# Full-width weighted sums in neighbourhood attention, with the state-key products and the first weight splits moved

### Which function is being tuned?

```python
def step(S, inp):                                  # gated delta rule, one chunk
    q_dec, k_dec, u, w, qk, g_last = inp
    v_new = u - w @ S                              # uses the keys times the state
    o = q_dec @ S + qk @ v_new
    S = S * g_last + k_dec.T @ v_new
    return S, o

def one_row(r):                                    # attention of one grid row, per head
    r0 = clip(r - 4, 0, 16 - 8)                    # a band of 8 rows
    s = q_row @ k_band.T * 64 ** -0.5 + bias       # masked to 16 columns
    p = softmax(s)
    return p @ v_band

def first_block(x, ...):
    h = layer_norm(x) @ w_in
    o_gdn = gdn_mixer(...)                         # both directions of step()
    o_na = rms_norm(neighborhood_attention(q, k, v, rpb), na_norm_g)
    mix = concatenate([o_gdn, o_na]) @ w_out
    x = layer_norm(ALPHA * x + mix)
    ...                                            # feed-forward part
```

### What does the change do?

The weighted sum of a head pair becomes one matmul of 128x128 per two band rows instead of two of 64 columns, and its result takes 128 columns per pair. ScalarE's square and VectorE's normalising product read the two diagonal blocks, in two instructions each. The normalised values go to a block-diagonal tile, cleared once, and the fold becomes one matmul per pair instead of two. Apart from that, the state-key products of both directions are issued at the end of slot 6, instead of one before and one after the level product of slot 7; the splits of the first output-projection units are issued in the last slot of the stage; and the first half of the residual is loaded at the end of the mixer's transfers, once all scores have been read.

```diff
--- before.py
+++ after.py
@@ -1055,7 +1055,7 @@
         n_zsq = Region(slots_at[0], slots_at[1]).take("n_zsq", [P, NP, GRID])
         n_last = Region(slots_at[3], slots_at[3] + 8 * UNIT)
         n_vx = [n_last.take(f"n_vx{j}", [P, NP * P]) for j in range(2)]
-        n_z = n_last.take("n_z", [P, NP, GRID])
+        n_z = n_last.take("n_z", [P, NP, P])
         n_small = n_last.take("n_small", [P, 8, NP])
         N_MAX, N_MAX2, N_NEG, N_SUM, N_INV, N_INV2, N_SS, N_R = range(8)
 
@@ -1186,10 +1186,6 @@
                     nc.tensor.matmul(o, g_S[d][:, h, :], g_qd[d][:, h, :], start=True, stop=False)
                     last = nc.tensor.matmul(o, g_vn[d][:, h, :], g_qk[d][:, m % 2, h, :], start=False, stop=True)
                 last.then_inc(gs["o"], 1)
-
-            def state_keys(n, d):
-                pe.wait_ge(gs["S"], once(n, d))
-                heads(gbank(d, 0), g_kT[:, :, toks(chunk_of(n, d))], g_S[d]).then_inc(gs["kS"], 1)
 
             def step_turned(n, d):
                 pe.wait_ge(gs["A"], once(n, d))
@@ -1215,8 +1211,6 @@
                 if s == 0 and n == TC:
                     step_out(m, 1)
                     step_out(m, 0)
-                if s == 7 and n >= 0:
-                    state_keys(n, 0)
                 if 1 <= s <= 12 and s % 2 and n >= 0:
                     for d in range(2):
                         pe.wait_ge(gs["Dt"], level(n, d, l - 1))
@@ -1236,8 +1230,10 @@
                             half_heads(gbank(d, 2), g_D[d], g_gu[d], l, 1 - d).then_inc(gs["X"], 1)
                     if l == NL - 1:
                         last_level(2, g_D, g_gu, lambda d: d, gs["X"])
-                if s == 7 and n >= 0:
-                    state_keys(n, 1)
+                if s == 6 and n >= 0:
+                    for d in range(2):
+                        pe.wait_ge(gs["S"], once(n, d))
+                        heads(gbank(d, 0), g_kT[:, :, toks(chunk_of(n, d))], g_S[d]).then_inc(gs["kS"], 1)
                 if s == 8 and n >= 0:
                     for d in range(2):
                         c = toks(chunk_of(n, d))
@@ -1433,8 +1429,8 @@
                 return [(0, BAND, r0, dr0)]
             return [(GRID, BAND, r0, dr0), (0, GRID, r0 + KR - 1, dr0 + KR - 1)]
 
-        def out_heads():
-            return ps[:, 7, 0:NP * GRID].rearrange("p (c x) -> p c x", c=NP)
+        def diagonals(t, width):
+            return [(slice(GRID * j, GRID * j + GRID), t[GRID * j:GRID * j + GRID, :, width * j:width * (j + 1)]) for j in range(2)]
 
         def na_pe(pe):
             def score(k, c):
@@ -1468,11 +1464,7 @@
                         v = n_vx[i % 2][:, c * P:(c + 1) * P]
                     else:
                         v = n_v[:, (r0 + 1) // 2 + t - 1, c * P:(c + 1) * P]
-
-                    for j in range(2):
-                        part = slice(GRID * j, GRID * j + GRID)
-                        last = nc.tensor.matmul(ps[part, 7, c * GRID:(c + 1) * GRID], n_pt[c][:, t, part], v[:, part], start=(t == 0),
-                                                stop=(t == KR // 2 - 1))
+                    last = nc.tensor.matmul(ps[:, 7, c * P:(c + 1) * P], n_pt[c][:, t, :], v, start=(t == 0), stop=(t == KR // 2 - 1))
                 last.then_inc(na["av"], 1)
 
             pe.wait_ge(nb_done, 1)
@@ -1497,10 +1489,7 @@
                     if p == 11:
                         pe.wait_ge(na["z"], k + 1)
                         for c in range(NP):
-                            for j in range(2):
-                                part = slice(GRID * j, GRID * j + GRID)
-                                last = nc.tensor.matmul(ps[part, 7, c * GRID:(c + 1) * GRID], n_z[part, c, :], const("fold")[part, :],
-                                                        start=True, stop=True)
+                            last = nc.tensor.matmul(ps[:, 7, c * GRID:(c + 1) * GRID], n_z[:, c, :], const("fold"), start=True, stop=True)
                         last.then_inc(na["f"], 1)
                 yield
 
@@ -1535,7 +1524,9 @@
                         turned(k, 3)
                     if p == 9:
                         act.wait_ge(na["av"], NP * k + NP)
-                        nc.scalar.activation(n_zsq[:, :, :], out_heads(), ACT.Square).then_inc(na["sq"], 1)
+                        for j, (part, block) in enumerate(diagonals(ps[:, 7, :].rearrange("p (c x) -> p c x", c=NP), GRID)):
+                            ins = nc.scalar.activation(n_zsq[part, :, :], block, ACT.Square)
+                        ins.then_inc(na["sq"], 1)
                     if p == 10:
                         act.wait_ge(na["ss"], k + 1)
                         nc.scalar.activation(n_small[:, N_R, :], n_small[:, N_SS, :], ACT.Ln, bias=param("eps6"), scale=1.0 / GRID)\
@@ -1567,6 +1558,7 @@
                                                          accum_out=n_small[:, N_MAX + j, c:c + 1])
                 ins.then_inc(na["m"], 1)
 
+            nc.vector.memset(n_z[:, :, :], 0.0).then_inc(n_zero, 1)
             for i in range(GDN_STEPS):
                 for k, p in na_rows(i):
                     if p < 4:
@@ -1593,8 +1585,13 @@
                         dve.wait_ge(na_comb, k + 1)
                         if k:
                             dve.wait_ge(na["f"], k)
-                        inv = n_small[:, N_INV2, :].unsqueeze(2).to_broadcast([P, NP, GRID])
-                        nc.vector.tensor_tensor(n_z[:, :, :], out_heads(), inv, ALU.mult).then_inc(na["z"], 1)
+                        else:
+                            dve.wait_ge(n_zero, 2)
+                        out = ps[:, 7, :].rearrange("p (c x) -> p c x", c=NP)
+                        for j, (part, block) in enumerate(diagonals(n_z, GRID)):
+                            inv = n_small[part, N_INV2, :].unsqueeze(2).to_broadcast([GRID, NP, GRID])
+                            ins = nc.vector.tensor_tensor(block, out[part, :, GRID * j:GRID * j + GRID], inv, ALU.mult)
+                        ins.then_inc(na["z"], 1)
                 yield
 
         na_odd, na_inv2, na_comb = sem("na_odd"), sem("na_inv2"), sem("na_comb")
@@ -1661,6 +1658,8 @@
                     act.wait_ge(n_copied, X_IN + 16 * len(HELD))
                     act.wait_ge(na["of"], NP * 3)
                     mix1_hi(act, 0, (0, 1, 2, 3))
+                    split_act(act, ahead1[0])
+                    split_act(act, ahead1[1])
                 yield
 
         def gout_dve(dve):
@@ -1670,6 +1669,7 @@
                         out_norm(dve, i)
                 if s == 13 and n == TC - 1:
                     mix1_lo(dve, 0, (0, 1, 2, 3))
+                    split_dve(dve, ahead1[0])
                 yield
 
 
@@ -1700,8 +1700,7 @@
 
         def end1_act(act):
             out_sq(act, 5, 2 * TC - 1)
-            for u in ahead1:
-                split_act(act, u)
+            split_act(act, ahead1[2])
             out_sq(act, 6, 2 * TC - 1)
             out_rs(act, 5, SUM_BANKS[5])
             out_sq(act, 7, 2 * TC)
@@ -1709,8 +1708,8 @@
             mix1_hi(act, 0, (4, 5, 6, 7))
 
         def end1_dve(dve):
-            for u in ahead1:
-                split_dve(dve, u)
+            split_dve(dve, ahead1[1])
+            split_dve(dve, ahead1[2])
             out_norm(dve, 5)
             mix1_lo(dve, 0, (4, 5, 6, 7))
 
@@ -1807,6 +1806,9 @@
                             sp.wait_ge(gs["kt"], 2 * n + 2)
                             sp.wait_ge(na["of"], RO.index(2 * c + 1) + 1)
                             sp.dma_start(g_kT[:, :, toks(c)], n_of[:, HELD[c], :, :]).then_inc(n_copied, 16)
+            sp.wait_ge(na["s"], NP * ROWS)
+            sp.wait_ge(na["m"], NP * ROWS)
+            residual_sp(sp, 0)
 
         def residual_sp(sp, h):
             sp.dma_start(tokens(h), g["x1"][:, :, h * HALF:(h + 1) * HALF]).then_inc(x_landed[h], 16)
@@ -3123,7 +3125,6 @@
             sp.wait_ge(na["av"], NP * ROWS)
             for u in order[FIRST1:FIRST1 + SLOTS]:
                 if u.z == 0:
-                    residual_sp(sp, 0)
                     sp.wait_ge(na["of"], ROWS)
                 load_sp(sp, u)
             residual_sp(sp, 1)
```

### What did one profiled run look like?

The page is one execution under the profiler, slowest core; times in us unless marked ns, Lnnn a source line. Parts: engine busy times, 40 slices in busy tenths (PEclk is TensorE's granted clock), DMA queues, the critical chain, the costliest instruction groups (busy, mean ns, idle before and its releaser), DMA issues.

```text
span 3819.0 us, 50386 instructions
## 1 busy us (share of the span) xinstructions
PE 3771.0 (99%) x21074; PEld 3038.9 (80%) x21074; DVE 2194.3 (57%) x3336; ACT 1561.6 (41%) x2494; POOL 17.1 (0%) x34
## 2 busy tenths in 40 slices
PE   8999999999999999999999999999999999999998
PEld 5777777778888878888888889888787778788887
DVE  5631888866434658746578655266555256555333
ACT  5441555544333534445444433333334233334333
POOL 0000000000000000000000000000000000000000
PEclk9999999999999999999999999999999999999999
DMA  5122000042422222222222322222222222223222
GB/s 194 45 71 58 13 8 16 27 145 90 122 95 95 92 89 78 88 93 90 94 78 78 100 93 90 89 83 83 83 94 90 92 87 84 78 94 116 94 95 87
DMA packets 113976, 323.63 MB, mean 85 GB/s; under 512 B 27016, under 2 KB 34136, under 8 KB 113752
## 3 DMA queue, kind: packets, MB, share of 16 engines
q1 hardware_dynamic: 111512, 314.91, 25.2%
q0 software_dynamic: 2240, 5.51, 0.7%
HBM read 303.86 MB, written 18.06 MB: 84 GB/s over the span
## 4 chain that ended last, share of the span: by engine, by line
PE 95%; DVE 3%; ACT 1%; issue 1%; DMA 0%; SPq 0%; DVEq 0%; ACTq 0%
PE ps L314 53%; PE ps L292 28%; PE ps L1155 2%; PE ps L1448 1%; PE ps L728 1%; PE ps L1161 1%; PE ps L2593 1%; PE ps L928 1%; PE ps L1474 1%; PE ps L2028 1%; DVE n_s L1566 1%; PE ps L1456 1%; ACT n_s L1510 0%; PE ps L1254 0%; PE ps L424 0%
## 5 line engine op out<-in xcount | busy, mean ns | idle before, releaser
L314 PE MATMUL ps<-a,w_hi 128*128 128x512 f32 (+1 forms) x6064 | 1843.1, 389 | 3.6 <-issue 1.9
L314 PEld LDWEIGHTS ps<-a,w_hi 128*128 128x128 f32 x6064 | 1110.9, 188 | 265.0 <-issue 16.4
L314 PE MATMUL ps<-a,w_lo 128*128 128x512 f32 (+1 forms) x3032 | 1147.9, 385 | 0.0
L263 DVE TENSOR_TENSOR w_lo<-w_raw,w_hi 128x1024 fp32r<-128x1024 f32 x539 | 657.8, 1221 | 412.8 <-ACT w_hi L258 410.0
L258 ACT ACTIVATE w_hi<-w_raw 128x1024 fp32r<-128x1024 f32 x539 | 563.6, 1050 | 518.9 <-DMA w_raw<-in_w_mlp 324.3
L314 PEld LDWEIGHTS ps<-a,w_lo 128*128 128x128 f32 x3032 | 563.1, 188 | 120.2
L292 PE MATMUL ps<-h_hi,w_hi 128*128 128x512 f32 x1536 | 489.6, 400 | 0.0
L292 PE MATMUL ps<-h_hi,w_lo 128*128 128x512 f32 x1536 | 480.8, 395 | 0.0
L292 PE MATMUL ps<-h_lo,w_hi 128*128 128x512 f32 x1536 | 480.3, 394 | 0.0
L359 DVE TENSOR_TENSOR h_lo<-u_sq,h_hi 128x512 fp32r<-128x512 f32 x192 | 132.9, 692 | 469.7 <-ACT h_hi L349 469.7
L364 DVE TENSOR_TENSOR xT<-xT,ps 128x1024 f32<-128x1024 f32 x192 | 234.1, 1219 | 255.7 <-PE ps L292 254.8
(11 more groups left out here) (366 smaller groups left out, 3044.5 us busy)
## 6 DMA issues: line engine op xcount, KB each, us to landing
w_raw<-in_w_mlp SPq DMA_DIRECT2D x384, 512.0 KB, 3.4
w_raw<-in_w_in SPq DMA_DIRECT2D x107, 512.0 KB, 3.4
w_raw<-in_w_out SPq DMA_DIRECT2D x48, 512.0 KB, 3.4
xT<-in_x SPq DMA_DIRECT2D x8, 512.0 KB, 8.7
x<-xT SPq DMA_DIRECT2D x2, 2048.0 KB, 8.3
xT<-x SPq DMA_DIRECT2D x2, 2048.0 KB, 11.8
rpb_rows<-in_rpb SPq DMA_DIRECT2D x1, 3810.0 KB
z<-staged SPq DMA_DIRECT2D x4, 512.0 KB, 3.9
```

The costliest lines, as they stand in the source:

```text
L263: nc.vector.tensor_tensor(w_lo[u.z][:, :], w_raw[u.z][:, :], w_hi[u.z][:, :].bitcast(F32), ALU.subtract).then_inc(w_split[u.z], 1)
L314: last = nc.tensor.matmul(ps[:, bank, 0:t1 - t0], w[:, k * P:(k + 1) * P], a[:, h, low, k, t0:t1], start=(i_k == 0 and i == 0), stop=(i_k ...
```

### How long did it take before?

| | |
|---|---|
| time, median of 3 runs | 3819.2 us (3818.99 to 3820.81) |
| profiled execution, own time | 3820.81 us |
| its span | 3819.0 us |
| TensorE busy | 3771.0 us (99%), granted clock 0.998 |
| VectorE busy | 2194.3 us (57%) |
| ScalarE busy | 1561.6 us (41%) |
| mixer stage, 385 to 783 us: TensorE / VectorE / ScalarE busy | 377.39 / 323.00 / 216.66 us |

### What was expected?

The prediction took the mixer stage, some 398 us, as one in which TensorE issues almost without a gap. Its terms, 19 - 1.6 - 1.6 - 1 = +15 us, gave 3834 us, range 3825 to 3842.

### What happened to the run time?

The kernel now needs 0.65% more time.

| | before | changed |
|---|---|---|
| time, median of 4 runs each | 3820.0 us | 3845.0 us |
| profiled execution, own time | 3820.81 us | 3843.8 us |
| its span | 3819.0 us | 3842.0 us |
| TensorE busy / records | 3771.0 us / 21074 | 3796.8 us / 20434 |
| VectorE busy | 2194.3 us | 2202.8 us |

The ratio is 1.0065 with a 95% interval of 1.0048 to 1.0083: the changed kernel is slower by 25 us. TensorE issues 640 records fewer and is busy 25.8 us longer.

The account below looks back on a forecast made before the run.

Parts of the forecast that it names:

- its three gains: Savings taken off: 1.6 us for the fold, 1.6 us for the moved state-key products, 1 us before the output projection.
- Its main term: Mixer stage: the wide weighted sum costs 3 x 0.7 + 0.3 = 2.4 us per chunk, 19 us in eight.
- Each of the 32 weighted-sum steps grows by about 0.7 us: TensorE, mixer stage: 1.08 us per step becomes 1.79 us, as L1155's 8 matmuls of that shape take; 22.7 us in all.
- Of four steps in a chunk one is partly hidden: The fourth step's score matmul ends 0.42 us before VectorE reads it, so only 0.3 us of that step gets through.
- The fold has half the matmuls and gains 0.1 us: TensorE's fold, 0.64 us, may become 0.45 to 0.9 us; taken as 0.1 us gained each, 1.6 us in all.
- The state-key products fill a wait of 0.46 us: Moved ahead of a score matmul waiting for VectorE; VectorE's order runs later, so 0.2 us kept per chunk, 1.6 us.
- The doubled square beside longer TensorE work costs little: ScalarE's second square in the mixer stage stands beside longer TensorE work and costs little; no figure given.
- Earlier splits and an earlier residual gain up to 1 us before the projection: They attack the 1.13 us before the output projection, at most 1 us.
- The strongest way to the other side: VectorE and ScalarE set the pace at weighted-sum ends; key products win back 7 us, fold and projection 2.6; 3815 us; chance of faster 0.05.

### Why was the prediction right in direction and too low in size?

The prediction was 3834 us, range 3825 to 3842, against a measured 3845.0: slower as forecast, by 25 us instead of 15. The steps that failed are its three gains: it took off 1.6 us for the wider fold, 1.6 us for the moved state-key products and 1 us for the earlier splits and residual, 4.2 us in all, and none of them showed in the time. Its main term, 19 us for the wide sum, was about right: with the wide sum and the reads of the diagonal blocks as the only changes, the profiled span was 17.8 us longer than before, and the median 21 us. All the other parts together then added 5.2 us in the spans (4 us in the medians) where 4.2 us had been taken off; 1.6 of the 5.2 us are a stretch at the lower clock in the profiled execution.

The main cause of the outcome is the wide weighted sum. Doing the two wanted 64x64 blocks of a head pair in one 128x128 matmul, instead of two 64-column matmuls on different halves of the array, lengthened a weighted-sum step from 1.08 us (32 records) to 1.78 or 1.98 us (16 records), on an engine that was busy for 377 of the stage's 398 us. With the wide sum as the only change of TensorE's work, a chunk (one step of the delta rule with its two attention rows) took 50.55 us instead of 48.31 and the kernel 3841.1 us instead of 3820.2; with the wide sum alone undone, a chunk took 48.87 us instead of 51.00 and the kernel 3830.2 us instead of 3845.0.

The steps of the prediction, one by one:

- *Each of the 32 weighted-sum steps grows by about 0.7 us, read from a matmul group of the same shape.* Right for the step: 1.78 us where nothing changes the tile shape (the part of the array that a matmul uses, 64*64 or 128*128 in the trace) in front. What was missed is the change of tile shape: the wide sum behind a level product (a small 64*64 product of the delta rule) takes 1.98 us, and the score matmul behind it takes 0.86 us where it took 1.05. One boundary of 0.19 us is gained in every step and, in half of them, one is lost. The Trainium skill, page "TensorEngine Tiling (Array Packing)", section Theoretical Speedup, gives up to 2x for a small dimension of at most 64; here 1.78 / 1.08 is 1.65, and behind a 64*64 product 1.98 / 1.08 is 1.83. Its section Key Properties says that a change of tiling mode drains the engine; the trace fits, with 0.19 us at each boundary.
- *Of four steps in a chunk one is partly hidden, so 2.4 us per chunk.* Near in number, but in part by luck. Undoing the sum gave back 2.13 us. Yet no step is hidden in the changed kernel: all four are on the chain, and what keeps the sum below four times 0.7 us is in part the score matmul behind each, which is 0.19 us shorter.
- *The fold has half the matmuls and gains 0.1 us.* Wrong in sign: 0.64 us became 0.85 us. A matmul with 64 streaming columns takes here about as long as one with 128: 0.85 us for 8 records is 0.106 us per record, and the sum's 1.78 us for 16 is 0.111. The sum's pace could be that of its streaming columns, as a score matmul of 512 takes 0.86 us and a quarter of that is 0.215 us, close to the 0.223 us of two records; for the fold's 64 columns the same reckoning gives half of what it takes. Both load 128 weight columns for each matmul, so for the fold a pace set by the weight load fits; no run took the load away. The Trainium skill, "TensorE: Matmul & The Clock Gate", section LDWEIGHTS, puts a load at the number of weight columns over 1.2 in ns, 107 ns for 128; the trace's 0.106 us per record agrees.
- *The state-key products fill a wait of 0.46 us, of which 0.2 us stay.* Not borne out. They do fill it, but the score matmul behind them is later, VectorE's transposes and level mask stand behind its read of the scores, and a later level product waits 0.42 us for the mask. With fold and key products both in their old form a chunk was 0.46 us shorter, while two later chunks, in which the output norm runs beside, were 0.36 us longer. Of the 0.46 us the fold on the chain accounts for 0.21, which leaves about 0.25 us as the cost of the key products; that is an estimate, as no run put them back alone.
- *The doubled square beside longer TensorE work costs little.* Right: with only the doubled reads left, of ScalarE and VectorE both, a chunk took 48.40 us against 48.31, and the kernel 3822.3 us against 3820.2.
- *Earlier splits and an earlier residual gain up to 1 us before the projection.* Wrong in sign: from the last fold to the first projection matmul it took 6.7 us instead of 4.1. Of these 2.6 us, 0.7 came without the two moves: with only the doubled reads, and with these and the wide sum, it took 4.8 us. The other 1.9 us are the moves'. The residual's 2 MB went out 2.7 us ahead of the weights, which landed 8.1 us after their issue, and the splits that wait for them stood ahead of the last evictions (copies of results out of TensorE's accumulation memory) in ScalarE's and VectorE's order. Either move undone gave back 1.6 to 1.8 us of this.

In the spans of the two profiles the difference is 23.0 us: 20.5 us up to the last fold (the prediction had 16 for the chunks; they grew by 2.7 us each at first, by 1.8 us where the output norm runs beside them, and one by 4.3 us, of which 1.6 are the lower clock), 2.6 us from there to the projection (the prediction had -1), and nothing behind it. The strongest way to the other side that was named, 3815 us if under 0.2 us of each step survives, did not occur: all four steps of a chunk are on the chain.

### What carries over to other kernels?

Here, where only the diagonal blocks of a product are wanted and TensorE is the engine on the chain, two column tiles side by side (1.08 us) beat one full matmul with half the instructions (1.78 us): counting matmuls is no measure, time per step by tile shape is. Halving the streaming columns under full-width weights gained next to nothing here (0.106 against 0.111 us per record), so such a matmul is better priced from a row with the same weights. Before a split or a load is moved ahead, look at what stands behind it in the same engine's order and what is in the queue ahead of its data: the engine that waited here for weights landing 8.1 us after their issue held up the evictions behind them.

### What did the runs show of the hardware that was not expected?

The granted clock fell for a few microseconds in some executions, in the middle of a stage in which TensorE hardly rests. Windows of the changed kernel (us, busy us and count by engine, granted clock, DMA share, GB/s):

```profile
567.00:570.00 3.00, 2.58 (x62) 2.40 (x59) 2.97 (x10) 1.14 (x4) 0.00 (x0) 1.00 0.19 44
570.00:573.00 3.00, 3.00 (x26) 2.94 (x23) 2.03 (x8) 2.15 (x7) 0.00 (x0) 0.51 0.02 5
```

A clock of 0.51 is the lower of the two levels, 1.2 GHz. It came right after a level product's wait of 0.42 us for VectorE, and the chunk took 1.6 us longer than its neighbours (52.58 us from one group of products of the last slot to the next, against 51.00). The same wait in the chunk before was followed by no drop. Two more profiles have one drop each in the chunks, of about 7 us, and each follows the wait of the same level product, of 0.70 us there: with the narrow weighted sum (52.62 us, about 3.3 us too long) and with the splits put back (54.74 us, against 51.55 for the same chunk in the kernel with the residual put back). That last kernel has the wait of 0.70 us too, and no drop.

So three of the four profiles with moved key products have such a drop. None of the four with the key products in their old place has one in the chunks, though TensorE waits there for VectorE up to 1.11 us at a time. One profile of each kernel does not show that the move is the cause. The profiled execution of the changed kernel was the fastest of its five (3843.8 us against a median of 3845.0), that of the kernel before lay above its median (3820.81 against 3820.0), so the medians differ by 2 us more than the spans; how much of this comes from the clock stays open.
